# Two groups of modulation rows worked beside the choice of tokens of the first block, not beside the choice of keys of the second

**Profile.** How to read it: one execution, slowest core, us unless ns; L and a number is a source line. 1 busy time by engine, 2 the same in 40 slices (tenths; PEclk the granted TensorE clock), 3 DMA queues, 4 the chain that set the end, 5 groups by cost and what they waited for, 6 DMA issues and landing times. The chain is left out here.

```text
span 4429.1 us, 51780 instructions
## 1 busy us (share of the span) xinstructions
PE 3624.2 (82%) x18146; PEld 2903.9 (66%) x18146; DVE 2642.6 (60%) x3036; ACT 1976.7 (45%) x2426; POOL 796.4 (18%) x677
## 2 busy tenths in 40 slices
PE   5999799478674699995999998885789748999982
PEld 3877566478663588884777775462577646777772
DVE  3264377466456698996443342786433337888875
ACT  2153055344321577774222322561454116777762
POOL 0010300233220023222100000241242011111113
PEclk7999899689887799997999998796799878999996
DMA  6254520544330799997322222235421619999995
GB/s 207 70 201 165 174 108 14 145 124 125 122 134 34 288 388 394 396 396 245 114 69 85 74 73 75 100 137 203 164 68 36 181 49 364 392 392 392 392 345 205
DMA packets 448484, 846.06 MB, mean 191 GB/s; under 512 B 90855, under 2 KB 196519, under 8 KB 442155
## 3 DMA queue, kind: packets, MB, share of 16 engines
q1 hardware_dynamic: 409374, 733.76, 46.8%
q0 software_dynamic: 26704, 92.08, 5.9%
q10 hardware_dynamic: 12224, 17.83, 1.1%
HBM read 702.15 MB, written 136.70 MB: 189 GB/s over the span
## 5 line engine op out<-in xcount | busy, mean ns | idle before, releaser
L1453 DVE TENSOR_TENSOR exp_w_rest<-exp_raw,exp_w_top 128x2048 fp32r<-128x2048 f32 x402 | 910.8, 2289 | 191.4 <-ACT exp_w_top L1359 190.6
L1359 ACT CAST exp_w_top<-exp_raw 128x2048 fp32r<-128x2048 f32 x402 | 767.5, 1915 | 291.3 <-DMA exp_raw<-in_moe_w 102.4
L1260 PE MATMUL exp_up<-exp_w_top,exp_xt_top 128*128 128x512 f32 x1072 | 427.6, 399 | 8.2 <-DVE exp_xt_rest L1458 5.3
L1262 PE MATMUL exp_up<-exp_w_top,exp_xt_rest 128*128 128x512 f32 x1072 | 424.6, 396 | 0.0
L1261 PE MATMUL exp_up<-exp_w_rest,exp_xt_top 128*128 128x512 f32 x1072 | 423.7, 395 | 0.0
L3623 PE MATMUL proj_acc<-proj_h_top,proj_w_top 128*128 128x512 f32 (+1 forms) x848 | 332.9, 393 | 14.0 <-DVE proj_h_rest L3516 8.2
L3625 PE MATMUL proj_acc<-proj_h_top,proj_w_rest 128*128 128x512 f32 (+1 forms) x848 | 322.1, 380 | 0.0
L3624 PE MATMUL proj_acc<-proj_h_rest,proj_w_top 128*128 128x512 f32 (+1 forms) x848 | 321.8, 379 | 0.0
L1260 PEld LDWEIGHTS exp_up<-exp_w_top,exp_xt_top 128*128 128x128 f32 x1072 | 205.3, 192 | 53.0 <-issue 10.4
L1262 PEld LDWEIGHTS exp_up<-exp_w_top,exp_xt_rest 128*128 128x128 f32 x1072 | 204.9, 191 | 44.5
L1261 PEld LDWEIGHTS exp_up<-exp_w_rest,exp_xt_top 128*128 128x128 f32 x1072 | 205.2, 191 | 43.9
(11 more groups left out here) (579 smaller groups left out, 8330.6 us busy)
## 6 DMA issues: line engine op xcount, KB each, us to landing
exp_raw<-in_moe_w SPq DMA_DIRECT2D x210, 1024.0 KB, 13.4
exp_raw<-in_w_gate SPq DMA_DIRECT2D x64, 1024.0 KB, 9.3
exp_raw<-in_w_up SPq DMA_DIRECT2D x64, 1024.0 KB, 8.3
exp_raw<-in_w_down SPq DMA_DIRECT2D x64, 1024.0 KB, 8.8
proj_raw<-in_w_in SPq DMA_DIRECT2D x39, 1024.0 KB, 5.3
proj_raw<-in_w_mod SPq DMA_DIRECT2D x24, 1024.0 KB, 4.9
scratch_rows<-exp_y POOLq DMA_DIRECT2D x35, 512.0 KB
gdn_x<-scratch_g_t SPq DMA_DIRECT2D x16, 768.0 KB, 7.6
```

The source lines that it names most:

```text
L1260: pe.matmul(out, l_top, w_top[s][:, cs], start=(kk == 0), stop=False)
L1262: last = pe.matmul(out, l_rest, w_top[s][:, cs], start=False, stop=(kk == n_k - 1))
L1359: act.copy(w_top[slot(at, u, Q)][:, :], raw[slot(at, u, R)][:, :]).then_inc(top_done, 1)
L1453: dve.tensor_tensor(w_rest[s][:, :], raw[slot(at, u, R)][:, :], w_top[s][:, :].bitcast(F32), ALU.subtract).then_inc(rest_done, 1)
```

**Timings so far.**

| what | us |
|---|---|
| median of 3 runs | 4440.63 (4439.46 to 4445.3) |
| the profiled execution | 4430.82 |
| its span | 4429.1 |
| TensorE busy | 3624.2 (82%) |
| VectorE busy | 2642.6 (60%) |
| ScalarE busy | 1976.7 (45%) |
| GpSimd busy | 796.4 (18%) |

**Task.**

```python
# first block: expert choice, n = 1024, cap = 128
aff = jax.nn.softmax((t @ w_router).astype(jnp.float32), axis=-1)
gate, idx = lax.top_k(aff.T, cap)
...
# second block
mod = jax.nn.silu(c) @ w_mod[l] + b_mod[l]               # (1024) @ (1024, 6144)
sh1, sc1, g1, sh2, sc2, g2 = jnp.split(mod, 6, axis=-1)
h = x
u = modulate_2(h, norm1_g[l], sh1, sc1)
...
_, sel = lax.top_k(score, topk)                           # in dsa_attention, topk = 256
...
h = h + g1[:, None, :] * mix
u2 = modulate_2(h, norm2_g[l], sh2, sc2)
h = h + g2[:, None, :] * hier_moe(u2, ...)
return rmsnorm(h, final_g)
```

**Modification.** The loads, products, additions and stores of groups two and three leave `pick_and_project` and enter `mix_project_choose`. There they have five slots, laid over tiles whose use is over; two units are requested at the seventh tile, three at the eighth, the others as slots come free. TensorE works them behind the transposes of the affinities, ScalarE copies the two banks out and GpSimd adds the bias. The condition's load and its Silu stand earlier in the same phase.

```diff
 def mix_project_choose(...):
+        m_buf = ([w_raw[i][:, :, :].rearrange("p k c -> p (k c)") for i in range(2)]
+                 + [weight[:, :, :, :].rearrange("p b h e -> p (b h e)"), res[:, 0:2, :].rearrange("p b c -> p (b c)"),
+                    y[:, 0:2].rearrange("p b h e -> p (b h e)")])
+        m_bias = back[:, 0:2, :]
+        m_rows = gt[:, 0:2, :]
...
+                def load_mod(u):
+                    if u >= SLOTS:
+                        sp.wait_ge(m_used, u - SLOTS + 1)
+                    kk, lo = u % KD, (u // KD + 1) * GROUP
+                    sp.dma_start(m_buf[u % SLOTS], mod_w[kk * P:(kk + 1) * P, lo:lo + GROUP]).then_inc(m_in[u % SLOTS], 16)
...
+                sp.dma_start(c_in[:, :], columns(cond), allow_slow_non_contiguous=True).then_inc(cond_in, 16)
                 for t in range(NT2):
...
+                    if t == NT2 - 2:
+                        sp.wait_ge(w_done, KD // 2)
+                        load_mod(0)
+                        load_mod(1)
+                    if t == NT2 - 1:
+                        for u in range(2, SLOTS):
+                            load_mod(u)
...
                     store_xn(t)
+                for u in range(SLOTS, N_M):
+                    load_mod(u)
+                sp.wait_ge(m_added, 2)
...
+                sp.wait_ge(m_stored, 128)
                 sp.wait_ge(chosen, 1)
...
 gpsimd, at the end:
+                pool.wait_ge(m_bias_in, 128)
+                for g_no in range(2):
+                    pool.wait_ge(m_copied, g_no + 1)
+                    pool.tensor_tensor(m_rows[:, g_no, :], m_rows[:, g_no, :], m_bias[:, g_no, :], ALU.add).then_inc(m_added, 1)
 scalar, in the loop and at the end:
+                    if t == 1:
+                        act.wait_ge(cond_in, 16)
+                        act.wait_ge(cond_zeroed, 1)
+                        act.activation(c_act[:, :, 0], c_in[:, :], ACT.Silu).then_inc(cond_done, 1)
+                for g_no in range(2):
+                    act.wait_ge(m_ready, g_no + 1)
+                    act.copy(m_rows[:, g_no, :], acc[:, g_no, :]).then_inc(m_copied, 1)
 tensor, behind the transposes:
+                pe.wait_ge(cond_done, 1)
+                pe.wait_ge(gained, 2 * NT2)
+                for u in range(N_M):
+                    g_no, kk = u // KD, u % KD
+                    pe.wait_ge(m_in[u % SLOTS], 16 * (u // SLOTS + 1))
+                    for q in range(4):
+                        last = pe.matmul(acc[32 * q:32 * q + 32, g_no, :], c_act[:, kk, :], m_buf[u % SLOTS][:, q * BANK:(q + 1) * BANK],
+                                         start=(kk == 0), stop=(kk == KD - 1))
+                    last.then_inc(m_used, 1)
...
 def pick_and_project(...):
-                    if r == 1:
...
-                for u in range(N_M):
-                    if u >= 2:
-                        sp.wait_ge(m_used, u - 1)
-                    g, kk = u // KD, u % KD
-                    sp.dma_start(m_buf[u % 2][:, :], mod_w[kk * P:(kk + 1) * P, (g + 1) * GROUP:(g + 2) * GROUP]).then_inc(m_in[u % 2], 16)
...
-                for u in range(N_M):
-                    modulate(u)
...
-                    if t == NT2 - 2:
-                        dve.wait_ge(m_ready, 1)
-                        dve.wait_ge(m_bias_in, 128)
-                        for g in range(2):
-                            dve.tensor_tensor(m_rows[:, g, :], IS[:, 0, g * BANK:(g + 1) * BANK], m_bias[:, g, :], ALU.add).then_inc(m_added, 1)
```

More of the change, by code:

```diff
@@ L2593, in mix_project_choose @@
 def mix_project_choose(nc, name, k, o_da, o_dir, gate, subln_g, gdn_g, w_out, residual, gain, norm_g, shift, scale, w_router,
-                       x1, x1_n, idx_out, gate_out):
+                       x1, x1_n, idx_out, gate_out, cond, mod_w, mod_b, mod_out):
     H = HEADS1 + H2
@@ L2605, in mix_project_choose @@
     LB = 3
+    GROUP = 4 * BANK
+    N_M = 2 * KD
+    SLOTS = 5
     with Phase(nc, name) as ph:
@@ L2637, in mix_project_choose @@
         idx = ph.sb("idx", [N_EXP1, CAP1], U32)
+        c_in = ph.sb("c_in", [P, KD])
+        c_act = ph.sb("c_act", [P, KD, 32])
+        m_buf = ([w_raw[i][:, :, :].rearrange("p k c -> p (k c)") for i in range(2)]
[3 more added lines that the diff above has]
+        m_rows = gt[:, 0:2, :]
         turned_y = ph.ps("turned_y", [P, KD, P])
@@ L2680, in mix_project_choose @@
         stored = ph.sem("stored")
+        cond_in = ph.sem("cond_in")
+        cond_zeroed = ph.sem("cond_zeroed")
+        cond_done = ph.sem("cond_done")
+        m_bias_in = ph.sem("m_bias_in")
+        m_in = [ph.sem(f"m_in{i}") for i in range(SLOTS)]
+        m_used = ph.sem("m_used")
+        m_ready = ph.sem("m_ready")
+        m_copied = ph.sem("m_copied")
+        m_added = ph.sem("m_added")
+        m_stored = ph.sem("m_stored")
         w_v = w_out.rearrange("(k p) n -> p k n", p=P)
@@ L2733, in _ @@
                         load_res(t + LB)
-                    store_xn(t)
+                    if t == NT2 - 2:
[7 more added lines that the diff above has]
+                            for q in range(4):
+                                lo = (g_no + 1) * GROUP + q * BANK
+                                sp.dma_start(m_bias[32 * q:32 * q + 1, g_no, :], mod_b[lo:lo + BANK].rearrange("(a c) -> a c", a=1)).then_inc(m_bias_in, 16)
+                    store_xn(t)
+                for u in range(SLOTS, N_M):
+                    load_mod(u)
+                sp.wait_ge(m_added, 2)
+                for g_no in range(2):
+                    for q in range(4):
+                        lo = (g_no + 1) * GROUP + q * BANK
+                        sp.dma_start(mod_out[0:1, lo:lo + BANK], m_rows[32 * q:32 * q + 1, g_no, :]).then_inc(m_stored, 16)
+                sp.wait_ge(m_stored, 128)
                 sp.wait_ge(chosen, 1)
@@ L2882, in _ @@
                 last.then_inc(aff_ready, 1)
+                pe.wait_ge(cond_done, 1)
[3 more added lines that the diff above has]
+                    pe.wait_ge(m_in[u % SLOTS], 16 * (u // SLOTS + 1))
+                    for q in range(4):
+                        last = pe.matmul(acc[32 * q:32 * q + 32, g_no, :], c_act[:, kk, :], m_buf[u % SLOTS][:, q * BANK:(q + 1) * BANK],
+                                         start=(kk == 0), stop=(kk == KD - 1))
+                    last.then_inc(m_used, 1)
+                    if kk == KD - 1:
+                        pe.wait_ge(m_used, u + 1)
+                        pe.sem_inc(m_ready, 1)
             @block.vector
             def _(dve):
+                dve.memset(c_act[:, :, :], 0.0).then_inc(cond_zeroed, 1)
                 dve.wait_ge(g_in, 32)
@@ L3674, in _, with pick_and_project @@
                 walk(turn, group)
-def pick_and_project(nc, name, k, kw, qi_t, causal, dist, pick, c_t, kv_g, w_uk, w_uv, k_t, v, act_t, w, gate_t, out_t, cond, mod_w, mod_b, mod_out):
+def pick_and_project(nc, name, k, kw, qi_t, causal, dist, pick, c_t, kv_g, w_uk, w_uv, k_t, v, act_t, w, gate_t, out_t):
     H = IDX_H
@@ L3688, in pick_and_project @@
     SHARED = 2 * (KC - 3 * R)
-    GROUP = 4 * BANK
-    N_M = 2 * KD
     COLS = [7, 5, 4, 6, 3, 2]
@@ L3728, in pick_and_project @@
         o = ph.sb("o", [P, OB, BANK])
[L3729 to L3734, removed]
         IS = ph.ps("IS", [P, 2, SEQ])
@@ L3768, in pick_and_project @@
         pick_stored = ph.sem("pick_stored")
[L3769 to L3777, removed]
         w_v = w.rearrange("(k p) n -> p k n", p=P)
@@ L3813, in _ @@
                 load_w(0)
-                sp.dma_start(c_in[:, :], columns(cond), allow_slow_non_contiguous=True).then_inc(cond_in, 16)
                 for i in range(XB, N_ROWS):
@@ L3834, in _ @@
                     sp.dma_start(pick[t * P:(t + 1) * P, 0:(t + 1) * P], sel_of(t)).then_inc(pick_stored, 16)
[L3835 to L3840, removed]
                 sp.wait_ge(pick_stored, 16 * (NT2 - FIRST))
@@ L3927, in _ @@
                     product(g)
[L3929 to L3936, removed]
-                for u in range(N_M):
-                    modulate(u)
-                pe.wait_ge(m_used, N_M)
-                pe.sem_inc(m_ready, 1)
             @block.scalar
@@ L4022, in _ @@
                     count_signs(r)
-                    if r == 1:
-                        act.wait_ge(cond_in, 16)
-                        act.wait_ge(cond_zeroed, 1)
-                        act.activation(c_act[:, :, 0], c_in[:, :], ACT.Silu).then_inc(cond_done, 1)
                     while g < (min(KV, 3 * r) if r < 14 else KV + (r - 13) * 3 // 4):
@@ L4081, in _ @@
                 dve.memset(eps[:, :], EPS)
-                dve.memset(c_act[:, :, :], 0.0).then_inc(cond_zeroed, 1)
                 dve.wait_ge(w_turned, 1)
@@ L4722, in build @@
                            a["w_out"][0], a["x"][0], mod("mod1", 2), a["norm2_g"][0], mod("mod1", 3), mod("mod1", 4), a["w_router"][0],
-                           s["x1"], s["x1_n"], s["choice"], s["affinity"])
```

(4 more changed lines are left out.)

**Estimate beforehand.** VectorE was taken to set the end in both places. From 4440.6 us, 29.0 less (27.0 wait and additions, 1.3 stores, 0.7 Silu) and 1.0 more gave 4412.6 us, range 4406 to 4421.

**Effect.** Run time went down by 0.6%.

The changed kernel takes 4414.6 us (median of 4 runs, 4409.68 to 4420.32), the kernel before in the same comparison 4441.72 us. The ratio is 0.994, interval 0.9925 to 0.9955: 20 to 33 us less. The two profiled executions are closer, 4430.82 and 4409.68 us, with spans of 4429.1 and 4408.0 us; the profiled execution of the kernel before lies 8.6 us under the fastest of its four runs. The part that TensorE's clock may have in this is told with the account of the prediction.

A forecast was written before the change was run, and what follows sets the result against it.

The forecast's parts named there:

- the sum: Whole kernel: 29.0 us less at the end of the key choice and between count rounds, 1.0 us more in the mixing phase.
- VectorE's wait at the end of the key choice: End of the key choice: without the wait and two additions, the last row tile starts 27.0 us earlier.
- The tail: Behind the last tile of the key choice: no longer storing the modulation rows saves an estimated 1.3 us.
- The Silu between the rounds of counts: Key choice, ScalarE: losing a 1.28 us table load and 0.22 us activation saves at most 1.5 us, 0.7 taken.
- What enters the mixing phase is hidden: Mixing phase: the moved work stays hidden in 64.00 us of maxima; loads, GpSimd additions and column load add 1 us.
- The length of the hidden work: Beside the maxima: eleven transfers at 3.37 us, about 37 us, plus about 10 for copies, additions, stores: 47 of 64 us.
- The feared case: Mixing phase: transfers taking three times as long, 10.1 us each, end 57 us past the maxima; time about 4470 us.

**Why the prediction was right, and which terms were mis-sized.**

The prediction was 4412.6 us, 28.0 us under the median before; measured were 4414.6 us, 27.1 us under it. The mechanism was right: the work that VectorE waited for is gone from the key choice, and it costs next to nothing in its new place. That the two times agree within 2 us is partly luck: the interval of the gain reaches from 20 to 33 us, and a term that the sum did not have, TensorE's clock, moves one phase by 6.6 us.

**The main cause: VectorE's wait at the end of the key choice.** In the kernel before, VectorE was done with its last row tile but one, then waited until TensorE had worked all sixteen weight units (transfers of 1 MB, each with its products), added the bias, and only then worked the last tile. Taking this away was to give 27.0 us. Between these two tiles (the prediction calls the first of them the sixth; of six it is the fifth) lay 27.11 us, and 0.11 us in the changed kernel. With the units worked at both places the time did not fall (4437.81 against 4435.52 us, ratio 1.0009), so the gain comes from taking them out of the key choice. With the two additions alone moved behind the last tile the kernel became only 9.3 us faster (ratio 0.9979, 0.9969 to 0.9988), and VectorE still waited 16.37 us for TensorE: what ended the phase was the row of sixteen transfers and products, and taking it away gave the rest.

**The tail.** No longer storing the modulation rows at the end of the phase was to give 1.3 us. From VectorE's last instruction to the next phase's first load it was 3095.38 - 3090.20 = 5.18 us before and 3073.08 - 3069.36 = 3.72 us after, 1.46 less, near what was counted.

**The Silu between the rounds of counts.** ScalarE also lost a table load and a Silu of the condition, 1.5 us, between the first two rounds of counts; 0.7 us of them were counted. The second round got shorter by the whole 1.5 us (5.74 to 4.23). With the load and the Silu put back at that place in the changed kernel, it took 5.75 us again. From the first round to the last, four executions with the Silu took 165.17 to 166.41 us and two without it 163.54 and 164.60, 1.8 us apart in the mean, so the term was probably too small. The Trainium skill, page "ScalarE: Activation LUTs", section "What ACT_TABLE_LOAD costs", gives about 1283 ns for the load and about 1380 ns for a drain beside it. The load is 1.28 us in this trace too; the second part was not paid here, as 1.28 + 0.22 us of Silu already make up the 1.5.

**What enters the mixing phase is hidden.** This phase ends in the 64 us of maxima for the choice of tokens. The new work was to cost it 1 us; it took 265.16 us before and 265.57 after, and 265.55 in a kernel that worked the units there and at the old place too. The rounds of maxima take 4.0 us each in all of them. The length of the hidden work was mis-sized: 37 us for the eleven transfers that are not loaded ahead, at 3.37 us each, and 10 for copies, additions and stores, 47 us from the start of the maxima. TensorE's timeline in the changed kernel:

```profile
1389.99 2.62 PE L2946 MATMUL out_acc<-out_w_raw,out_c_act 128*32 128x512 f32 x16
...
1396.83 1.07 PE L2946 MATMUL out_acc<-out_w_raw,out_c_act 128*32 128x512 f32 x8 [1.65 <-DMA out_w_raw<-in_w_mod]
...
1422.72 1.06 PE L2946 MATMUL out_acc<-out_w_raw,out_c_act 128*32 128x512 f32 x8 [1.39 <-DMA out_w_raw<-in_w_mod]
```

It worked all sixteen units between 1390.0 and 1423.8 us, the last eleven at one in (1422.72 - 1396.83) / 10 = 2.59 us, and the stores were issued by 1428.2 us, after 38 us. So most of the difference is the end, 4.4 us in place of 10, and the rest the pace. The 3.37 us were also a miscount of the pace of the two slots before: the 43.85 us between two issues hold twelve steps and not thirteen, 3.65 us each. With that the sum would have been 50 us, still inside the 64. With all of the work done twice, the rows came 41.2 us later and the choice 14.7 us later, so 26.5 us of room were left, not 17. The feared case, units at three times the time, stayed away.

**What the sum left out: TensorE's clock in the scoring of keys.** In the profiled pair the key choice fell by only 23.6 us (365.80 to 342.20), since the first of the rounds of counts, which follow the scoring, began 6.6 us later in the phase. The windows below cover the same 16 us, from 91 us of the phase on, in four kernels. Their columns are the length, then the busy time of TensorE's products, its weight loads, VectorE, ScalarE and GpSimd, each with the number of instructions, then the granted clock, the DMA share and GB/s. Before:

```profile
2820.58:2836.58 16.00, 15.52 (x40) 6.91 (x39) 12.05 (x10) 9.16 (x10) 2.35 (x1) 0.90 0.10 34
```

The changed kernel:

```profile
2821.88:2837.88 16.00, 16.00 (x27) 6.49 (x26) 9.67 (x9) 7.30 (x9) 2.35 (x1) 0.50 0.19 67
```

The kernel before with the additions behind the last tile:

```profile
2822.51:2838.51 16.00, 16.00 (x28) 6.62 (x27) 9.67 (x9) 7.30 (x9) 2.35 (x1) 0.50 0.21 67
```

The changed kernel with the units worked twice:

```profile
2842.19:2858.19 16.00, 15.52 (x39) 6.82 (x38) 11.65 (x11) 9.66 (x10) 2.35 (x1) 0.88 0.14 49
```

At 0.50, that is 1.2 GHz, TensorE gets through 27 products in the time of 40, and ScalarE waits longer for them, as one line of the kernel before and one of the changed kernel show:

```profile
2831.54 1.02 ACT L3964 ACTIVATE pick_rel<-pick_IS 128x1024 f32<-128x1024 f32 x1 [0.69 <-PE pick_IS L3872]
2830.92 1.02 ACT L3986 ACTIVATE pick_rel<-pick_IS 128x1024 f32<-128x1024 f32 x1 [2.01 <-PE pick_IS L3907]
```

Both clocks occur with the change and without it, so the change neither brings the late rise nor prevents it; whether it makes it likelier, six executions do not show. Executions in which the clock rose at the same place can be compared. Early in both, the key choice took 365.80 us in the kernel before and 336.36 us in the kernel with the units worked twice, whose key choice is that of the changed kernel: 29.4 us less, where the sum had 29.0 for this place. Late in both, it took 375.03 us with the units worked at both places and 342.20 us in the changed kernel: 32.8 us less; the larger gain is mostly that the sixteen units took 56.3 us there against 54.3 in the kernel before, and the rounds of counts 1.0 us more. So the place is worth 29 to 33 us at one clock, and the sum's 29.0 lies at the lower end. The 27.1 us between the medians, with an interval of 20 to 33, do not contradict that; which clock the timed runs had there is not on record.

What makes the clock rise early in one execution and late in another was not found out. One earlier sign is on record: in the two executions with the early rise the clock had already gone up to 2.4 GHz once at 19 and 20 us of the phase, in the four others at 22 to 23 us.

**What to carry to other kernels.**

Work that no later phase needs soon is well placed beside a stretch where one engine runs a serial chain of its own and the DMA engines are still, not at the end of a phase where an engine must wait for it. Before moving it, work out when it would end there and compare with the end of the chain: here 38 us of 64 were used, and the same work once more stuck out by 14.7 us. Reordering alone brings only what stands behind the wait, here a 9.2 us tile.

**What was not expected of the hardware.**

TensorE's clock made two executions of the same scoring differ by 6.6 us in one phase. Before the rise the program is the same, and TensorE was busy through 10 of 10 us in the window before it (2809.58 to 2819.58 us in the kernel before, and at the same place of the phase in the five others), yet in four of six profiled executions the clock stayed at 1.2 GHz for some 20 us longer. The Trainium skill, page "TensorE: Matmul & The Clock Gate", Part 1 on the clock gate, says that the gate has two levels and that the point where it opens varies by about 500 ns from run to run. These traces show the two levels, but the point moved by some 20 us, which made 6 to 7 us in this phase.

Whole runs vary by more. The four runs of the changed kernel fall into two pairs, 4409.68 and 4409.85 us at a mean granted clock of 0.899 and 0.900, 4420.32 and 4419.35 us at 0.895. The profiled run is the one of 4409.68 us, in which the clock rose late in the key choice, so a rise as late as this does not by itself make a run one of the slower pair; where that pair lost its 10 us, a third of the gain, no profile shows. The mean of a few runs, or phases compared at the same clock, tells more than one pair of traces.

Sixteen transfers of 1 MB through two slots took 54 us from TensorE's first product to the end (3025.4 to 3079.6 us), 3.65 us each once the slots were full; through five slots, five of them loaded ahead, 34 us, 2.59 us each. Whether the number of slots alone makes the difference was not tested, since the place is another too.
